# A gates' product in a bank of its own, its later steps in other ticks, and cross attention's first transposes in order of tiles

## The edit

The gates' product takes bank 7 instead of the next of banks 4 and 5, so the banks of the tiles behind it are handed out one place later. In the ticks of attention the cumulative sum of the gates moves from 6 to 5, the running maximum from 8 to 9 and the exponential from 9 to 10. The transposes ahead of cross attention take banks 0 to 6 for groups 0 to 6 at once and go tile by tile, with a wait for each tile; group 7 follows in bank 7.

```diff
+def pe_cross_features(k, pe):
+    bs = [k.banks.take(pe, k.dve if f % 2 else k.act, "hT", "x", f, among=ROUTER_BANKS) for f in range(7)]
+    for t in range(4):
+        xn = k.XNx[:, t, :].rearrange("p (q k) -> p k q", k=8)
+        pe.wait_ge(*k.dve.done("xn", "x", t))
+        for f in range(7):
+            i = pe.e.transpose(bs[f][:, t * 128:(t + 1) * 128], xn[:, f, :], k.ident)
+            if t == 3:
+                i.then_inc(*k.pe.step("hT", "x", f))
+    b = k.banks.take(pe, k.dve, "hT", "x", 7, among=(7,))
+    for t in range(4):
+        xn = k.XNx[:, t, :].rearrange("p (q k) -> p k q", k=8)
+        i = pe.e.transpose(b[:, t * 128:(t + 1) * 128], xn[:, 7, :], k.ident)
+    i.then_inc(*k.pe.step("hT", "x", 7))
...
 def pe_among(k, pe, what, i):
     P, A, V, R = k.pe, k.act, k.dve, k.ring
     if what == "gates":
-        b = k.banks.take(pe, V, "gates", among=AMONG_BANKS)
+        b = k.banks.take(pe, V, "gates", among=(7,))
...
-GATE_AT = {"in": 2, "abs": 3, "softplus": 4, "sum": 6, "max": 8, "exp": 9, "rows": 12, "out": 13}
+GATE_AT = {"in": 2, "abs": 3, "softplus": 4, "sum": 5, "max": 9, "exp": 10, "rows": 12, "out": 13}
...
 def pe_cross(k, pe):
     P, A, V, B, R = k.pe, k.act, k.dve, k.banks, k.ring
-    pe_features(k, pe, "x", k.XNx, 4)
+    pe_cross_features(k, pe)
```

## What the kernel has to compute

```python
def first_block(...):
    x = x + hybrid_mixer(rms_norm(x, norm_mix_g[l]), w_in[l], w_out[l], ...)
    x = x + cross_attention(rms_norm(x, norm_x_g[l]), rms_norm(mem, norm_mem_g[l]), ...)
    x = x + hierarchical_moe(rms_norm(x, norm_ffn_g[l]), ...)
...
def hybrid_mixer(h, w_in, ...):
    proj = h @ w_in
    dq, dk, dv, mq, mk, mv, mo, mi, mf = jnp.split(proj, ...)   # mi, mf: 4 + 4 gate columns
    y_da = diff_attention(...)            # 4 heads x 2 maps, causal softmax
    qk = jax.nn.silu(causal_depthwise_conv(jnp.concatenate([mq, mk], axis=-1), ...))
    y_ml = mlstm_chunkwise(..., mi + ml_gate_b[0], mf + ml_gate_b[1], ml_norm_g)
    return jnp.concatenate([y_da, y_ml], axis=-1) @ w_out
...
# in mlstm_chunkwise
lfc = jax.nn.log_sigmoid(gates(f_pre))
a = jnp.cumsum(lf, axis=-1)
m_row = jnp.maximum(log_inter, jnp.max(log_d, axis=-1))
h = num / jnp.maximum(jnp.abs(den), jnp.exp(-m_row))[..., None]
...
def cross_attention(h, mem_n, wq, wk, wv, wo):
    q = (h @ wq).reshape(bsz, seq, X_HEADS, X_HEAD_DIM)
```

## Baseline

| | |
|---|---|
| time, median of 3 runs | 1742.62 us (1742.18 to 1742.92) |
| profiled execution | 1742.52 us, span 1741.0 us |
| TensorE matmuls busy | 1603.9 us, 92% of the span |
| VectorE busy | 719.4 us, 41% |
| ScalarE busy | 478.4 us, 27% |
| chain that ended last | PE 70%, DMA 21% (expert weights 16%), DVE 7%, ACT 2% |

### One profiled run, no edit

How to read it: one execution, slowest core, us unless ns; L and a number is a source line. 1 busy time by engine, 2 the same in 40 slices (tenths; PEclk the granted TensorE clock), 3 DMA queues, 4 the chain that set the end, 5 groups by cost and what they waited for, 6 DMA issues and landing times.

```text
span 1741.0 us, 15341 instructions
## 1 busy us (share of the span) xinstructions
PE 1603.9 (92%) x5808; PEld 788.0 (45%) x5808; DVE 719.4 (41%) x1529; ACT 478.4 (27%) x980; POOL 366.4 (21%) x348
## 2 busy tenths in 40 slices
PE   7998999999999699998888887999989999999998
PEld 4434456644554333333333333544456444445653
DVE  3846535254252312111101101538995132799621
ACT  2022232101221101000000000546764224576420
POOL 4700000001000111111212100127750002684100
PEclk9999999999999799988988989999999999999999
DMA  9511032456264599999999999702202130020101
GB/s 336 193 49 49 0 121 97 151 203 238 73 230 210 198 404 406 406 404 411 406 403 407 403 413 367 261 1 69 77 1 92 49 115 1 25 97 24 49 1 48
DMA packets 72401, 325.98 MB, mean 187 GB/s; under 512 B 10458, under 2 KB 13682, under 8 KB 59904
## 3 DMA queue, kind: packets, MB, share of 16 engines
q1 hardware_dynamic: 64976, 310.23, 45.9%
q0 software_dynamic: 6144, 10.52, 1.8%
q10 hardware_dynamic: 1200, 4.17, 0.6%
HBM read 320.60 MB, written 12.68 MB: 191 GB/s over the span
## 4 chain that ended last, share of the span: by engine, by line
PE 70%; DMA 21%; DVE 7%; ACT 2%; issue 1%; POOL 0%; SPq 0%; POOLq 0%; DVEq 0%; ACTq 0%
PE bank L190 66%; DMA arena<-in_w 16%; DMA arena<-x_rows,arena 3%; DVE arena L2621 2%; PE bank L2219 1%; DMA x_rows<-arena 1%; DVE bank L2671 1%; DMA arena<-y_rows 0%; DMA arena<-in_x 0%; PE bank L929 0%; PE bank L592 0%; DVE arena L2693 0%; PE bank L680 0%; PE bank L2152 0%; DVE arena L2680 0%
## 5 line engine op out<-in xcount | busy, mean ns | idle before, releaser
L190 PE MATMUL bank<-arena 128*128 128x512 f32 (+11 forms) x4944 | 1504.0, 546 | 87.3 <-DMA arena<-in_w 50.5
L190 PEld LDWEIGHTS bank<-arena 128*128 128x128 f32 (+5 forms) x4944 | 683.6, 176 | 837.8 <-issue 782.7
L2854 POOL TENSOR_TENSOR arena<-arena 128x512 f32<-128x512 f32 x180 | 202.9, 1127 | 126.8 <-ACT arena L2460 106.1
L1891 POOL TENSOR_TENSOR arena<-arena 128x1 f32<-128x1 f32 (+2 forms) x44 | 34.1, 775 | 591.4 <-DVE arena L1282 341.8
L1834 DVE SCALAR_TENSOR_TENSOR arena<-arena,bank 64x512 f32<-64x512 f32 x32 | 24.0, 750 | 316.0 <-ACT arena L1247 316.0
L2460 ACT ACTIVATE arena<-arena 128x512 f32<-128x512 f32 x180 | 126.3, 722 | 24.2 <-POOL arena L2854 23.8
L1013 ACT COPY arena<-bank 128x512 f32<-128x512 f32 (+3 forms) x115 | 61.1, 538 | 226.7 <-PE bank L190 130.6
L1247 ACT ACTIVATE arena<-bank,arena 64x512 f32<-64x512 f32 x32 | 21.9, 684 | 363.1 <-PE bank L190 363.1
L1912 POOL DMA_INDIRECT y_rows<-arena x32 | 32.3, 1011 | 407.3 <-ACT arena L1258 224.1
L1294 DVE SCALAR_TENSOR_TENSOR arena<-arena 128x512 f32<-128x512 f32 x84 | 78.4, 933 | 2.7
L1827 DVE TENSOR_TENSOR arena<-bank,arena 128x512 f32<-128x512 f32 x32 | 22.1, 692 | 106.5 <-PE bank L929 106.5
(11 more groups left out here) (268 smaller groups left out, 884.6 us busy)
## 6 DMA issues: line engine op xcount, KB each, us to landing
arena<-in_w SPq DMA_DIRECT2D x96, 2048.0 KB, 40.3
arena<-in_w_in SPq DMA_DIRECT2D x15, 2048.0 KB, 12.6
arena<-in_w_ada SPq DMA_DIRECT2D x12, 2048.0 KB, 8.9
arena<-in_w_out SPq DMA_DIRECT2D x6, 2048.0 KB, 7.8
arena<-in_w_xk SPq DMA_DIRECT2D x2, 2048.0 KB, 9.7
arena<-in_w_xv SPq DMA_DIRECT2D x2, 2048.0 KB, 10.5
arena<-in_w_xq SPq DMA_DIRECT2D x2, 2048.0 KB, 10.0
arena<-in_w_xo SPq DMA_DIRECT2D x2, 2048.0 KB, 8.4
```

Of the source, the lines that this page charges most:

```text
L190: i = pe.e.matmul(o, l, r, start=first and j == 0, stop=last and j == len(pairs) - 1)
L2854: pool.e.tensor_tensor(yc, yc, k.prod[l][n % 4], ALU.add).then_inc(*k.pool.step("sum", l, f, j))
```

## Forecast, written ahead of the run

The prediction took the kernel, where the change acts, to be bound by TensorE's own order of work. Its terms, 0.6 + 2.3 + 1.9 + 1.9 = 6.7 us, gave 1736.0 us, 8 times in 10 within 1733.5 to 1740.0.

## On the chip

New time over old: 0.995, so faster.

| | before | after |
|---|---|---|
| time, median | 1742.62 us (1742.18 to 1747.65, 5 runs) | 1735.63 us (1733.76 to 1736.77, 5 runs) |
| ratio after to before, 95% interval | | 0.995 (0.9937 to 0.9963) |
| profiled execution | 1742.52 us, span 1741.0 us | 1736.77 us, span 1735.3 us |

The change is faster by 7.0 us by the medians (0.4%), inside the forecast range. An average does not show where: on the page of the kernel after, TensorE's share of the span has not moved.

A forecast was written before the change was run, and what follows sets the result against it.

The forecast's parts named there:

- the gates' product waits for the value tile's copy: Mixer: the gates' product starts after the last value tile's copy because both used bank 4; bank 7 saves 0.6 us.
- TensorE waits for the gates' bias: Mixer: TensorE idles 2.34 us because the first conv tile wants the gates' bank; bank 7 saves 2.3 us.
- the sum in the path of a score step: Mixer: cumulative sum between a score's mask and row maximum; one tick earlier it lies beside a 7 us projection, saving 1.9 us.
- cross attention's transposes: Cross attention: 18 of 29 transposes move into idle time; queries start at about 415.4 instead of 417.28, saving 1.9 us.
- the maximum and the exponential nothing: Mixer: maximum and exponential move by one tick under another projection, with no gain or cost.
- The rest hangs on TensorE's progress: After the edits: what follows, the experts' weight loads too, hangs on TensorE; nearly all of 6.7 us arrives at the end.
- The feared loss in the experts' weight stream: Experts: weight stream, 16% of the chain, swallows the lead; time stays at 1742.0 us; chance within 0.2% was 0.12.

## Review

### Why the prediction was right, and where its terms were not

The forecast was 6.7 us and 1736.0 us; the change gives 7.0 us and 1735.63 us. The main cause is that TensorE no longer stands still in the gates' steps. With the gates' product in a bank of its own the stretch from the copy of the last value tile to the first score transposes shrank from 20.76 us to 16.36 us, by 4.40 us, with that edit alone and in the changed kernel alike. The earlier tick of the cumulative sum gave 2.44 us more (alone) or 2.43 us (in the changed kernel). That the sum came out so close is in part luck: the forecast counted waits and left out the clock that TensorE is granted behind them, which made two terms too small by 2.3 us together and one too large by 1.7 us.

| part | forecast | measured |
|---|---|---|
| the gates' product waits for the value tile's copy | 0.6 us | about 0.3 us |
| TensorE waits for the gates' bias | 2.3 us | 2.3 us, and 1.8 us of low clock behind it |
| the sum in the path of a score step | 1.9 us | 1.8 us, and 0.6 us of low clock behind it |
| cross attention's transposes | 1.9 us | 0.2 us |

- *The wait for the copy was 0.6 us.* The copy lasts 0.59 us, but TensorE still had a score product in hand; its idle time there was 0.25 us. The term was read from the duration of the copy where the idle time before the gates' product was wanted.
- *The wait for the bias is worth 2.3 us.* Too little. After 2.34 us without work the granted clock was 0.61 over the next 4 us, and the first weight loads came every 0.85 us instead of 0.43 us. With the wait left in place and filled with matmuls that nobody reads, the same stretch shrank by 1.76 us. Of the 4.40 us, 2.34 us are the wait, 1.76 us the clock, and the 0.3 us that is left is put down to the copy.
- *The sum is worth 1.9 us, the maximum and the exponential nothing.* Right: the wait fell from 3.06 to 1.25 us. The low clock behind it added some 0.6 us, which varies: with the new ticks the stretch between the first two marks took 21.46 to 21.48 us in three traces and 19.82 us in a fourth, in which the clock held. The maximum, now beside another projection, showed no wait of its own: the rest of the attention takes 88.31 us before and after.
- *Cross attention starts its queries 1.9 us earlier.* This step failed as a gain. Counted from the last addition, the first query weights come 8.4 us after it instead of 10.0 us, so 1.6 us were won. But the low clock only changed its place. In the old order it follows the wait for the normalised rows and falls on the transposes: 16 of the 29 came every 0.21 us instead of 0.11 us, which is some 1.6 us of their 5.13 us, and the clock was back when the queries began. In the new order the transposes run at full clock, TensorE waits 1.91 us for the copies right ahead of the queries, and from 408 to 411 us, in their first matmuls, the granted clock is 0.50: 1.4 us go back (six weight loads from 408.59 to 411.78 us, where they took from 417.25 to 419.08 us before). The stage takes 66.84 us in place of 67.04 us. With matmuls laid into that wait, and the bias product in a bank that comes free sooner, it took 65.03 us at full clock. The change with its cross attention part taken out had a median 8.3 us under the kernel before, and that part alone had a ratio of 1.001 (0.9999 to 1.0021): it is worth next to nothing as it stands. By an estimate from the same rows, a full clock in the old order would give the 1.6 us without any new order; no run tries that.
- *The rest hangs on TensorE's progress.* It held: a lead of 7.3 us at the first transposes of the probabilities, 7.0 us in the medians. The feared loss in the experts' weight stream did not show; that part of the program varies by some 6 us between executions (1264.9 to 1270.7 us from there to the end in eight traces), without a sign of the change.

Of the clock the Trainium skill, page "TensorE: Matmul & The Clock Gate", section "What's actually happening", says that the array runs at half rate unless recent activity has released the throttle. The traces agree: 0.50 and 0.61 of full speed behind waits, and 1.00 where those waits were filled.

What stays open: another fall of the clock, behind the attention's last transposes, has no wait ahead of it. TensorE was busy 11.94 of 12 us there; the clock averaged 0.86 in five traces, before and after among them, and 1.00 in three, which were some 0.6 us faster over that stretch (53.05 us in place of 53.61 to 53.67). No run shows why.

### What to carry to other kernels

On a kernel bound by TensorE, price a wait as its length and the slow matmuls behind it: here 2.34 us of waiting cost 4.1 us. For the same reason, work moved forward into idle time is only worth it if it does not open a new wait ahead of dense work; 1.6 us won ahead of the queries came back as 1.4 us of low clock, and filling the hole with matmuls that nobody reads won those 1.4 us back. Read the granted clock of the stretch behind each wait before adding up a sum, also where it falls on the work that is to be moved, and the idle time of the engine that waits rather than the duration of what it waits for.

### What the runs showed of the hardware

The clock does not fall after every short wait, and not in every execution. After the same wait of 1.25 us ahead of score step 4 it fell in three traces (24 matmuls in 9.26, 9.41 and 9.61 us) and held in a fourth (7.97 us); after the waits between 160 and 222 us it held in the kernel before and fell three times in the kernel with cross attention alone, where the program up to there is the same: 4.3 us between two executions of the same instructions. The Trainium skill, page "TensorE: Matmul & The Clock Gate", section "What's actually happening", calls the number of slow matmuls at the start of a kernel run-variable; these rows show the same in the middle of one. The clock also acts on transposes: 128x128 fp32 ones came every 0.21 us at 0.50 and every 0.11 us at 1.00. A single trace can thus be off by several microseconds for reasons that are not in the change; the gains that repeated to within 0.1 us were those of stretches whose clock was about the same in the traces compared.
